# Expert outputs added to residual rows in DRAM by indirect transfers, in place of a gather at the end

**Profile.** How to read it: one execution, slowest core, us unless ns; L and a number is a source line. 1 busy time by engine, 2 the same in 40 slices (tenths; PEclk the granted TensorE clock), 3 DMA queues, 4 the chain that set the end, 5 groups by cost and what they waited for, 6 DMA issues and landing times.

```text
span 1258.2 us, 19817 instructions
## 1 busy us (share of the span) xinstructions
PE 1057.9 (84%) x7404; PEld 595.9 (47%) x7405; DVE 576.5 (46%) x1022; ACT 498.7 (40%) x855; POOL 118.7 (9%) x114
## 2 busy tenths in 40 slices
PE   4699999979999999997879981399999999999800
PEld 1255467646565656564445541144555455545400
DVE  1643433442525252526446756164445446444368
ACT  1432262343434343434233222255545546454333
POOL 0000001110101010101000105100000010000031
PEclk9799996789999999998879995699999999999955
DMA  9965410073626262316311216879979898879164
GB/s 335 336 229 174 143 41 1 20 201 114 188 76 188 80 184 77 104 48 214 95 52 67 86 47 194 293 267 382 318 269 341 279 343 302 280 278 352 50 225 179
DMA packets 149639, 234.37 MB, mean 186 GB/s; under 512 B 10630, under 2 KB 74227, under 8 KB 149370
## 3 DMA queue, kind: packets, MB, share of 16 engines
q1 hardware_dynamic: 135508, 197.93, 46.9%
q0 software_dynamic: 7168, 21.06, 4.9%
q10 hardware_dynamic: 6896, 14.45, 2.9%
HBM read 198.90 MB, written 34.51 MB: 186 GB/s over the span
## 4 chain that ended last, share of the span: by engine, by line
PE 72%; issue 7%; DVE 6%; DMA 6%; ACT 4%; SPq 2%; POOL 1%; POOLq 1%; DVEq 0%; ACTq 0%
PE banks L2283 9%; PE banks L2162 6%; PE banks L1784 6%; PE banks L1785 6%; PE banks L1786 5%; PE banks L2247 5%; PE banks L2249 4%; PE banks L2248 4%; PE banks L2293 3%; PE banks L2306 2%; PE banks L2063 2%; PE banks L1967 2%; DMA arena<-slot_rows,ids 1%; PE banks L2203 1%; PE banks L2034 1%
## 5 line engine op out<-in xcount | busy, mean ns | idle before, releaser
L1645 DVE SCALAR_TENSOR_TENSOR arena<-arena 128x2048 f16<-128x2048 f32 x64 | 143.8, 2288 | 103.0 <-ACT arena L1133 103.0
L1784 PE MATMUL banks<-arena 128*128 128x384 f16 (+1 forms) x472 | 156.2, 331 | 3.8 <-DVE arena L1239 3.4
L1785 PE MATMUL banks<-arena 128*128 128x384 f16 (+1 forms) x472 | 155.9, 330 | 0.0
L1786 PE MATMUL banks<-arena 128*128 128x384 f16 (+1 forms) x472 | 155.7, 330 | 0.0
L1133 ACT ACTIVATE arena<-arena 128x2048 f16<-128x2048 f32 x64 | 118.9, 1911 | 47.8 <-DMA arena<-in_moe_w_up_dram 23.5
L2283 PE MATMUL banks<-arena 128*128 128x512 f32 x256 | 113.7, 597 | 0.0
L2247 PE MATMUL banks<-arena 128*128 128x512 f16 x256 | 97.8, 382 | 2.6 <-DVE arena L1673 2.6
L2248 PE MATMUL banks<-arena 128*128 128x512 f16 x256 | 97.8, 382 | 0.0
L2249 PE MATMUL banks<-arena 128*128 128x512 f16 x256 | 97.5, 381 | 0.0
L2162 PE MATMUL banks<-arena 128*128 128x512 f16 x384 | 90.5, 399 | 1.8 <-DVE arena L1514 1.8
L1043 ACT ACTIVATE arena<-arena 128x128 f32<-128x128 f32 (+7 forms) x96 | 53.4, 557 | 96.0 <-DVE arena L1404 95.8
(11 more groups left out here) (344 smaller groups left out, 1643.6 us busy)
## 6 DMA issues: line engine op xcount, KB each, us to landing
arena<-in_moe_w_gate_dram SPq DMA_DIRECT2D x32, 1024.0 KB, 6.7
arena<-in_moe_w_up_dram SPq DMA_DIRECT2D x32, 1024.0 KB, 9.2
arena<-in_moe_w_down_dram SPq DMA_DIRECT2D x16, 2048.0 KB, 12.2
arena<-in_w_ada_dram SPq DMA_DIRECT2D x12, 2048.0 KB, 9.9
arena<-in_w_in_dram SPq DMA_DIRECT2D x18, 512.0 KB, 6.2
slot_rows<-arena SPq DMA_DIRECT2D x8, 1024.0 KB, 5.4
slot_rows<-arena ACTq DMA_DIRECT2D x32, 256.0 KB
out_dram<-arena SPq DMA_DIRECT2D x15, 512.0 KB, 3.4
```

The lines of the kernel that those rows point to most:

```text
L1645: v.scalar_tensor_tensor(out=w_lo[s][p // 2][:, part], in0=stage[p], scalar=WS, in1=w_hi[s][p // 2][:, part], op0=ALU.mult, op1=ALU.subtra ...
L1784: mm(out, hTh[:, k, tok], wh(k), start=(first and k == ks[0]), stop=False)
L1785: mm(out, hTh[:, k, tok], wl(k), start=False, stop=False)
L1786: done = mm(out, hTl[:, k, tok], wh(k), start=False, stop=(last and k == ks[-1]))
```

**Timings so far.**

| what | us |
|---|---|
| median of 3 runs | 1259.08 |
| profiled execution, its own time | 1259.86 |
| its span on the chip | 1258.2 |
| TensorE busy | 1057.9 (84%) |
| VectorE busy | 576.5 (46%) |
| ScalarE busy | 498.7 (40%) |
| GpSimd busy | 118.7 (9%) |
| HBM read, written | 198.90 MB, 34.51 MB |

**Task.**

```python
gate = jnp.einsum('nk,nke->ne', top_w, one_hot(top_idx, 16))        # two weights per token, sum 1
hid = silu(jnp.einsum('nd,edf->nef', x, wg)) * jnp.einsum('nd,edf->nef', x, wu)
y = jnp.einsum('nef,efd->nd', hid * gate[:, :, None], wd)
...
x = x + g2 * moe(h, ...)
y = rmsnorm(x, final_norm_g)
```

**Change tried.** The table that stage 3 scatters holds three numbers for each slot: the token's row, and its gate weight as a factor of the modulation row `g2` (prompt) or as a plain addend (samples). Stage 3 also stores the residual rows of the prompt into `sum_rows`; the sample rows there start as zeros. In the expert stage VectorE evicts the down product times a row of weights, and GpSimd adds it to the tokens' rows of `sum_rows` in DRAM by an indirect transfer; empty slots go to pad rows. A turn of GpSimd gathers for tile t and adds tile t-2, and waits for that add before it loads the next table. The last stage loads `sum_rows` in six plain transfers, normalises and stores. The fills of the slot rows with zeros in stage 2 give way to smaller ones.

```diff
-            def gather(t, at):
-                pool.dma_start(gidx[:], slot_token[bass.ds(at, P), :]).then_inc(gi_in, 16)
+            def turn(t, at, half):
+                n = HR if half else P
+                pool.wait_ge(tab_ok, t * 3 + 1)
+                pool.nop(nofuse=True)
+                nc.gpsimd.tensor_copy(tab_new[HR:P, 0:1], pad_id[HR:P]).then_inc(tab_ok, 1)
+                pool.wait_ge(tab_ok, t * 3 + 2)
+                pool.nop(nofuse=True)
+                pool.dma_start(tab_new[0:n], slot_table[bass.ds(at, n), :]).then_inc(gi_in, 16)
                 pool.wait_ge(gi_in, t * 16 + 16)
                 pool.nop(nofuse=True)
                 pool.wait_ge(xgT_ps, t + 1)
                 pool.nop(nofuse=True)
                 nc.gpsimd.indirect_dma_start(
-                    xg, None, h2_rows, bass.IndirectOffsetOnAxis(ap=gidx[:], axis=0)).then_inc(xg_in, 16)
+                    xg, None, h2_rows, bass.IndirectOffsetOnAxis(ap=tab_new[:, 0:1].bitcast(U32), axis=0)).then_inc(xg_in, 16)
+                add_rows(t)
+                pool.wait_ge(sum_out, t * 16 + 16)
+                pool.nop(nofuse=True)
+                nc.gpsimd.tensor_copy(tab_old, tab_mid).then_inc(tab_ok, 1)
+                pool.wait_ge(tab_ok, t * 3 + 3)
+                pool.nop(nofuse=True)
                 pool.wait_ge(xg_in, t * 16 + 16)
                 pool.nop(nofuse=True)
+                nc.gpsimd.tensor_copy(tab_mid, tab_new).then_inc(tab_ok, 1)
+
+            def add_rows(t):
+                pool.wait_ge(y_cp, t + 2)
+                pool.nop(nofuse=True)
+                nc.gpsimd.indirect_dma_start(
+                    sum_rows, bass.IndirectOffsetOnAxis(ap=tab_old[:, 0:1].bitcast(U32), axis=0), yM, None,
+                    compute_op=ALU.add).then_inc(sum_out, 16)
...
+            def weigh(t, half):
+                dve.wait_ge(tab_ok, t * 3 + 6)
+                n = HR if half else P
+                v.tensor_scalar(gm_row[0:n], g2b[0:n], tab_old[0:n, 1:2], tab_old[0:n, 2:3], ALU.mult, ALU.add).then_inc(gm_ok, 1)
+                dve.wait_ge(gm_ok, t + 1)
+                if half:
+                    dve.wait_ge(half_cp, t + 1)
+                    v.tensor_tensor(yM[0:HR], yM[0:HR], gm_row[0:HR], ALU.mult).then_inc(y_cp, 1)
+                else:
+                    dve.wait_ge(y_ps, t + 1)
+                    dve.wait_ge(sum_out, t * 16 + 32)
+                    v.tensor_tensor(yM, banks[:, 512 * 5:512 * 7], gm_row, ALU.mult).then_inc(y_cp, 1)
...
-                act.wait_ge(y_ps, t + 1)
-                act.wait_ge(yrow_out, t * 32 + 32)
-                A(yM[:, 0:2 * w], banks[:, 512 * 5:512 * 5 + 2 * w], ACT.Copy).then_inc(y_cp, 1)
-                act.wait_ge(y_cp, t + 2)
-                for j in range(2):
-                    src = yM[HR * j:HR * j + HR, 0:FF] if half else yM[:, FF * j:FF * j + FF]
-                    act.dma_start(slot_rows[bass.ds(u * HR, HR if half else P), FF * j:FF * j + FF], src).then_inc(yrow_out, 16)
...
-            for t in range(NT):
-                n = rows_of(t)
-                if t >= YS:
-                    pool.wait_ge(y_out[t % YS], 16 * (t // YS))
-                for j, dst in ((0, yA), (1, yB)):
-                    nc.gpsimd.indirect_dma_start(
-                        dst[t % YS][0:n], None, slot_rows,
-                        bass.IndirectOffsetOnAxis(ap=ids[0:n, 2 * t + j:2 * t + j + 1], axis=0)).then_inc(ya_in[t % YS], 16)
...
+            for i, (t0, t1) in enumerate(LOADS):
+                dst, src = (yS[:, t0:t1], sum_rows[t0 * P:t1 * P].rearrange("(t p) n -> p t n", p=P)) if t0 < PT else (yS[0:NB, PT], sum_rows[S:TOK])
+                sp.dma_start(dst, src).then_inc(sum_in[i], 16)
+            for i, t in enumerate((PT, *range(PT))):
+                sp.wait_ge(norm_ok, 2 * NT + i + 1)
+                sp.dma_start(yp[t * P:(t + 1) * P] if t < PT else ys, yS[0:rows_of(t), t]).then_inc(y_out, 16)
```

More of the change, by code:

```diff
@@ L56 @@
 FIRST = 4
-YS = 4
+LOADS = ((PT, NT), (0, 1), (1, 2), (2, 4), (4, 6), (6, 8))
 PIECE = 2048
@@ L65 @@
 CAP = 1152
+PADS = NE * CAP // P + 2
+ROWS = TOK + PADS + P // 2
 GN = S + P - 1
@@ L155, in build @@
     dist_far = nc.dram_tensor("dist_far", [HD * FN], F32, kind="Internal").ap()
-    h2_rows = nc.dram_tensor("h2_rows", [TOK, D], F32, kind="Internal").ap()
-    slot_token = nc.dram_tensor("slot_token", [NE * CAP + MH * HR, 1], U32, kind="Internal").ap()
+    h2_rows = nc.dram_tensor("h2_rows", [ROWS, D], F32, kind="Internal").ap()
+    slot_table = nc.dram_tensor("slot_table", [NE * CAP + MH * HR, 3], F32, kind="Internal").ap()
     q_rows = nc.dram_tensor("q_rows", [2, NB * P], F32, kind="Internal").ap()
@@ L160, in build @@
     mod_rows = nc.dram_tensor("mod_rows", [33, 4 * D], F32, kind="Internal").ap()
-    slot_rows = nc.dram_tensor("slot_rows", [SLOTS, D], F32, kind="Internal").ap()
+    sum_rows = nc.dram_tensor("sum_rows", [ROWS, D], F32, kind="Internal").ap()
     with ExitStack() as ctx:
@@ L168, in build @@
         banks = ctx.enter_context(nc.psum_tensor("banks", [P, 8 * 512], F32))
-        ids = ctx.enter_context(nc.sbuf_tensor("ids", [P, 5 * NT + 2], U32))
+        ids = ctx.enter_context(nc.sbuf_tensor("ids", [P, 2 * NT + 2], U32))
         etab = ctx.enter_context(nc.sbuf_tensor("etab", [1, NE + 1], I32))
-        gidx = ctx.enter_context(nc.sbuf_tensor("gidx", [P, 1], U32))
+        slots = ctx.enter_context(nc.sbuf_tensor("slots", [P, 10], F32))
         def V(off, cols, rows=P):
@@ L181, in bank @@
             return banks[0:rows, 512 * b:512 * b + cols]
+        tab_new, tab_mid, tab_old = (slots[:, 3 * i:3 * i + 3] for i in range(3))
+        pad_id = slots[:, 9:10]
         _s = [A_SMALL]
@@ L411, in build @@
         sel8 = R(NB)
-        zero_i = R(NE * CAP // P + 1)
+        w12 = R(2 * NT)
+        tabs = R(6 * NT).rearrange("p (t j n) -> p t j n", t=NT, j=2)
+        tok_f = R(1)
         X1 = V(A_X1, NT * D).rearrange("p (t n) -> p t n", t=NT)
@@ L436, in build @@
         yM = V(A_MOD + 2 * D, D)
+        gm_row = V(A_F, D)
         c0 = A_MOE
-        yA = [V(c0 + s * D, D) for s in range(YS)]
-        yB = [V(c0 + (YS + s) * D, D) for s in range(YS)]
-        sqj3 = V(c0 + 2 * YS * D, D)
+        yS = V(c0, NT * D).rearrange("p (t n) -> p t n", t=NT)
+        sqj3 = V(c0 + NT * D, D)
         fng = V(A_MOD + 3 * D, D)
@@ L475, in build @@
         part_ps = sem("part_ps"); part_ok = sem("part_ok"); sel_ok = sem("sel_ok"); spart_ok = sem("spart_ok"); ssum_ps = sem("ssum_ps"); slots_ok = sem("slots_ok"); rexp2 = sem("rexp2"); both_ok = sem("both_ok"); rank_ps = sem("rank_ps"); route_ok = sem("route_ok")
-        zero_ok = sem("zero_ok"); st_zero = sem("st_zero"); st_out = sem("st_out")
+        zero_ok = sem("zero_ok"); st_out = sem("st_out")
         gi_in = sem("gi_in"); xg_in = sem("xg_in"); piece_in = [sem(f"piece_in{r}") for r in range(4)]; down_in = [sem(f"down_in{r}") for r in range(2)]
         phi_ok = sem("phi_ok"); plo_ok = sem("plo_ok")
-        ya_sc = sem("ya_sc")
+        tab_ok = sem("tab_ok"); half_cp = sem("half_cp"); gm_ok = sem("gm_ok"); x1_out = sem("x1_out")
         xgT_ps = sem("xgT_ps"); xgT_hi = sem("xgT_hi"); xgT_ok = sem("xgT_ok"); g_ps = sem("g_ps"); u_ps = sem("u_ps")
         silu_ok = sem("silu_ok"); hid_ok = sem("hid_ok"); hidT_ps = sem("hidT_ps");
-        hidT_ok = sem("hidT_ok"); y_ps = sem("y_ps"); y_cp = sem("y_cp"); yrow_out = sem("yrow_out")
-        ya_in = [sem(f"ya_in{s}") for s in range(YS)]; mix_link = sem("mix_link"); rows_zero = sem("rows_zero")
-        y_out = [sem(f"y_out{s}") for s in range(YS)]
+        hidT_ok = sem("hidT_ok"); y_ps = sem("y_ps"); y_cp = sem("y_cp"); sum_out = sem("sum_out")
+        sum_in = [sem(f"sum_in{s}") for s in range(6)]; mix_link = sem("mix_link"); rows_zero = sem("rows_zero")
+        y_out = sem("y_out")
         stage_done = sem("stage_done")
@@ L523, in _ @@
         def _(sp):
-            sp.dma_start(V(A_CONST, CONST_COLS), consts).then_inc(const_in, 16)
+            sp.dma_start(V(A_CONST, CONST_COLS), consts[:, 0:CONST_COLS]).then_inc(const_in, 16)
             sp.wait_ge(cleared, 2)
@@ L640, in _ @@
                         load_cache(sK, ck, c + 1, sk_in)
[L641 to L646, removed]
+                    if c == 0 and b == 0:
+                        sp.wait_ge(cleared, 4)
+                        pads = lambda a, h: a[TOK:ROWS, 512 * h:512 * h + 512].rearrange("(t p) n -> p t n", p=(ROWS - TOK) // 2)
+                        for h in range(2):
+                            for dst in (h2_rows, sum_rows):
+                                sp.dma_start(pads(dst, h), zeros[0:(ROWS - TOK) // 2].unsqueeze(1).broadcast_to([(ROWS - TOK) // 2, 2, 512]))\
+                                  .then_inc(rows_zero, 16)
+                            sp.dma_start(sum_rows[S:TOK, 512 * h:512 * h + 512], zeros[0:NB]).then_inc(rows_zero, 16)
```

(131 more changed lines are left out.)

11 lines of the change are left out of this document (2 added, 9 removed).

**Outcome.** Run time went up by 5.0%.

| | us |
|---|---|
| kernel before, median of 4 runs (lowest, highest) | 1260.15 (1257.74, 1264.93) |
| kernel after, median of 4 runs (lowest, highest) | 1323.09 (1321.96, 1330.38) |
| ratio, 95% interval | 1.0501 (1.0452 to 1.055) |
| profiled execution after, its own time and span | 1330.38, 1328.8 |

The change makes the kernel 63 us slower. The traces are of one execution each, of 1259.86 and 1330.38 us, so their differences add up to some 70 us and not to 63. They part only where TensorE first needs gathered rows (802.7 and 803.4 us). In what follows the expert stage runs from TensorE's first work on gathered rows to its last down product, and the tail from there to the end of the span.

The account below looks back on a forecast made before the run. TensorE was taken to set the pace in the expert stage, with nothing on it in the tail after. Net 29 - 10 - 4 - 1 = 14 us gained, so 1245 us, range 1226 to 1270.

Parts of the forecast that it names:

- the tail: After the last down product: weighting moved into the expert stage and plain loads for 18 gathers, 29 us gained.
- loading, normalising and storing: Last stage: 4.2 MB in and 4.2 MB out, 22 us at 385 GB/s or 28 at 300, plus about 4.
- The 1 us for routing: Routing, ahead of the expert stage: the change costs 1 us there.
- the length of GpSimd's turn: Expert stage: a turn with the add takes some 16 to 17 us and fits a full tile's 19.15 us.
- stalls: Expert stage: 2 to 4 us for each of seven half tiles, less what prefetching hides, so 10 us lost.
- The way to the other side: Expert stage: 12 us adds make turns of 21 to 22 us, some 50 us lost, 1280 us; slower overall 0.22.
- 4 us for an add that reads its destination: Full-tile stretch of the expert stage: DMA share already 1.01, so the adds' extra reading costs 4 us more.

**Why the prediction was wrong.**

**The main cause.** GpSimd's turn in the expert stage became one chain, weighted rows, add, table copies, table load, gather, and it is longer than the tiles that it feeds. From one gather to the next GpSimd took 16.3 us on average before (22 turns from 808.73 to 1166.32 us), and there TensorE set the pace: 15 of 23 gathers waited for it. After, a turn took 20.7 us (813.28 to 1269.75), no gather waited for TensorE, and twelve times TensorE waited for a gather. 22 turns times 4.5 us are 99 us, and the stage, from TensorE's first work on gathered rows to its last down product, grew by 97.4 (389.0 to 486.4 us). Since the two engines keep step, these averages alone do not show which holds the other back; two runs do. With the adds left out the stage took 389.5 us; with all adds made, but the table loaded ahead, no wait for the add and the copies on VectorE, it took 391.9 us and the kernel 1238.2, 22 us less than before.

**Right: the tail.** The forecast was that weighting earlier and loading plain rows would save 29 us at the end. The tail, from the last down product on, fell from 66.5 to 39.0 us, 27.5 saved, and VectorE's work in it from 45.4 to 15.9 us. The terms are less good than the sum: after the last add had landed GpSimd took 6.03 us at the end of the stage, which the forecast lacked, and loading, normalising and storing took 24.4 us, where it had 26 to 32. That these cancel is luck. The 1 us for routing held: the stage began 0.7 us later.

**Wrong: the length of GpSimd's turn, and what it was held against.** The forecast gave a turn 7 us for the add, 1 for copies, 6.3 for the table and 2 for issuing, 16 to 17 us, and called that less than the 19.15 us of a full tile; stalls were then left to the seven half tiles alone, 10 us in all. Measured, as means over the stage, the add took 9.1 us from issue to landing (2.0 of issuing and 7.1 of waiting; 8.5 in the median, 12.9 at most), the copies 2.0, the table 4.1 and issuing the gather 1.3. Together that is 16.6 us, about what was forecast: the errors of the four terms cancel, which is luck. What made the turn 20.7 us are two terms that the forecast put at nothing: 2.0 us of waiting for the weighted rows (46.2 us over the stage; VectorE's program makes weight splits first) and 2.1 us of short idle times between the steps. And there was no slack to take them: by the forecast's own periods 16 full tiles of 19.15 us and seven half tiles of 10.8 are 382 us, 16.6 us a tile. TensorE's new waits came to 71.3 us, 42.0 in the seven half tiles and 29.3 in five of the full ones, which were to have none.

**Wrong: waits counted once.** The forecast charged TensorE only the time in which it stands. It stood 71.3 us longer, but the stage lost 97.4, and TensorE's busy time for the same products rose from 378.8 to 405.6 us: after one such wait, of 8.55 us, the granted clock was 0.55 for 9.8 us, nearly the lower level (1.2 GHz) throughout, and a half tile's down products, 3.65 us before, took 6.51. With the copies on VectorE and no wait for the add the kernel shows the same: waits of 2.2 to 4.3 us, 26.4 us in all, and a stage 49 us longer than before. How much of this extra busy time would have been waiting at the full clock, since TensorE was held up by GpSimd in any case, no run shows.

**The way to the other side was named, and its sum was too small.** The prediction put a 12 us add, and with it a turn of 21 to 22 us, 50 us lost and a time of 1280 us, among the less likely cases. The average turn was 20.7 us, though not for that reason: only the four slowest of the 24 adds took some 12 us or more. But 23 turns of 21 to 22 us are 483 to 506 us, against the 382 us of the tiles: 101 to 124 us lost, not 50. The stage took 486.4.

**Traffic was not it.** The forecast's 4 us for an add that reads its destination rested on the DMA share of 1.01 in the stretch of full tiles. A plain indirect write in place of the add took 1306.2 us (one run), 17 us less than the add; what it shortened is the same turn, by landings of 7.3 us for 8.5 (medians) and copies of 30.0 us in all for 46.2. The kernel with the table loaded ahead moved all of that traffic, at 291 GB/s and not 236, and TensorE waited 1.4 us for it.

**How the loss divides.** With the three copies moved to VectorE the kernel went from 1323.1 to 1309.0 us; without the wait for the add to 1281.5; with the next table loaded ahead to 1238.2. The first of these is a single run; the runs of the kernel after span 8.4 us. The steps are taken in this order, and in another order they might divide otherwise.

**What to carry to other kernels.**

When a transfer is added to an engine that also prefetches, write its whole turn down in order, with landing times under load and with what the engine waits for, and compare the turn with the average period of the work that it feeds, short tiles included: here 16.6 us and not 19.15. Once the turn is longer than that, every turn loses the difference. Before a transfer is called dear, look whether anything has to wait for it: with the adds' landing in GpSimd's chain the expert stage took 486.4 us, and 391.9 with second buffers for the table and the row numbers and the copies on VectorE, 2.4 more than with no adds at all. What is left of their cost is at the end, where nothing can hide the last one: 39.1 us of tail against 30.0 without adds. And price a wait of TensorE above its length: the products behind one took 6.51 us in place of 3.65.

**What the runs showed of the hardware.**

- A GpSimd copy of 128x3 numbers takes 0.19 us, and up to 2.0 us while VectorE runs weight splits of 2.29 us, which read two SBUF operands. The Trainium skill ("SBUF — State Buffer", section "SBUF: two separate sides") says that VectorE and GpSimd share a pair of ports as an exclusive lock, taken among others by a VectorE operation with two SBUF inputs against a GpSimd operation that reads SBUF, and that the loser blocks fully. The trace agrees: 2.01 us for a 128x3 copy and 2.08 for a 64x1 copy beside such splits, against 0.19 and 0.18 us.
- Issuing the same indirect transfer took GpSimd 2.0 us on average with accumulation and 1.3 without (medians 1.61 and 0.99). The last one of the stage, with no work on the compute engines beside it, landed after 6.35 us with accumulation and after 3.30 without.
- At the end of the stage the chain of the kernel after has 6.03 us of GpSimd (from 1298.38, at the line of the barrier between stages) after the last add has landed. With a plain write in place of the add it was 6.03 us too, with neither 3.99 us; in the kernel before, where the barrier came after ScalarE's last store had landed, some 0.3 us passed from there to GpSimd's next transfer. What GpSimd does in that time no run here shows; it is part of the 39 us tail.
